# Inverses stored in one transfer, lanes stored by SyncE, gate sums copied sooner, and token halves exchanged for heads 4 to 7

**Profiler page.** One profiled execution on the slowest core, in us unless ns is written; L12 is line 12 of the kernel. 1 busy time (PEld: TensorE's weight loads), 2 busy tenths in 40 slices (PEclk: granted clock), 3 DMA queues, 4 the chain that ended last, 5 costly groups with the idle time before them and its releaser, 6 DMA issues. The chain is left out here.

```text
span 914.1 us, 19411 instructions; the slowest of 8 cores (894.7 to 914.1 us)
## 1 busy us (share of the span) xinstructions
PE 788.8 (86%) x7102; PEld 706.2 (77%) x7102; DVE 603.0 (66%) x1332; ACT 465.4 (51%) x1301; POOL 387.8 (42%) x970
## 2 busy tenths in 40 slices
PE   0487888999999999998899999579995999999994
PEld 0477777778888888887778888558763899999994
DVE  5686677768878877876767756355544566654555
ACT  2575854765566667656556452064331555543331
POOL 0540246776777877777767866571000000000000
PEclk9997999999999999999999999766997899999997
DMA  6525545543543433346535355660011855555521
GB/s 172 199 66 117 117 97 124 123 84 88 119 118 85 114 89 100 86 103 147 148 87 172 107 162 140 215 185 13 1 35 52 298 184 182 181 186 175 182 93 47
DMA packets 129832, 114.19 MB, mean 125 GB/s; under 512 B 69293, under 2 KB 111957, under 8 KB 129738
## 3 DMA queue, kind: packets, MB, share of 16 engines
q1 hardware_dynamic: 110154, 110.60, 42.3%
q10 hardware_dynamic: 19584, 2.36, 1.8%
HBM read 93.28 MB, written 21.48 MB: 126 GB/s over the span
## 5 line engine op out<-in xcount | busy, mean ns | idle before, releaser
L1677 POOL TENSOR_TENSOR a_lane_t<-a_lane_a,a_lane_n 128x60 f32<-128x60 f32 (+21 forms) x474 | 167.6, 354 | 134.0 <-DVE a_lane_n L1205 61.9
L175 PE MATMUL a_product<-a_h_hi,a_w_hi 128*128 128x384 f32 (+4 forms) x544 | 195.1, 359 | 4.6 <-ACT a_row L1432 2.8
L1679 POOL TENSOR_TENSOR a_lane_n<-a_lane_n,a_lane_t 128x60 f32<-128x60 f32 (+21 forms) x474 | 172.1, 363 | 37.2
L176 PE MATMUL a_product<-a_h_lo,a_w_hi 128*128 128x384 f32 (+4 forms) x544 | 177.8, 327 | 0.0
L177 PE MATMUL a_product<-a_h_hi,a_w_lo 128*128 128x384 f32 (+4 forms) x544 | 177.7, 327 | 0.0
L2589 DVE TENSOR_TENSOR c_w_lo<-c_raw,c_w_hi 128x1024 fp32r<-128x1024 f32 x64 | 78.5, 1226 | 63.4 <-ACT c_w_hi L2534 63.4
L175 PEld LDWEIGHTS a_product<-a_h_hi,a_w_hi 128*128 128x128 f32 x544 | 107.2, 197 | 14.4 <-ACT a_row L1432 3.5
L176 PEld LDWEIGHTS a_product<-a_h_lo,a_w_hi 128*128 128x128 f32 x544 | 107.5, 198 | 0.0
L177 PEld LDWEIGHTS a_product<-a_h_hi,a_w_lo 128*128 128x128 f32 x544 | 107.1, 197 | 0.0
L1070 DVE SCALAR_TENSOR_TENSOR a_row<-a_pre,a_taps,a_row 128x384 f32<-128x384 f32 (+2 forms) x156 | 94.2, 606 | 5.2 <-ACT a_row L1432 0.9
L2534 ACT ACTIVATE c_w_hi<-c_raw 128x1024 fp32r<-128x1024 f32 x64 | 67.5, 1054 | 44.1 <-PE c_product L177 39.5
(11 more groups left out here) (281 smaller groups left out, 1688.1 us busy)
## 6 DMA issues: line engine op xcount, KB each, us to landing
c_raw<-in_w_ff SPq DMA_DIRECT2D x64, 512.0 KB, 3.6
a_lane_a<-scratch_at_lanes SPq DMA_DIRECT2D x72, 128.0 KB, 3.3
a_x<-in_x SPq DMA_DIRECT2D x16, 512.0 KB, 4.9
a_own_landed<-in_w_own SPq DMA_DIRECT2D x10, 512.0 KB, 6.1
a_raw<-in_w_kv SPq DMA_DIRECT2D x9, 512.0 KB, 8.1
k_kc<-scratch_proj SPq DMA_DIRECT2D x18, 256.0 KB, 4.0
a_vc<-scratch_proj SPq DMA_DIRECT2D x18, 256.0 KB, 3.9
scratch_proj<-a_row SPq DMA_DIRECT2D x8, 576.0 KB, 4.1
```

Of the source, the lines that this page charges most:

```text
L175: pe.matmul(out, w_hi, x_hi, start=first, stop=False)
L176: pe.matmul(out, w_hi, x_lo, start=False, stop=False)
L1677: pool.tensor_tensor(term, left, right, ALU.mult).then_inc(s["lane_steps"], 1)
L1679: pool.tensor_tensor(here, here, term, ALU.add).then_inc(s["lane_steps"], 1)
```

**Old kernel.**

| what | value |
|---|---|
| median of 3 runs | 914.3 us (912.59 to 916.01) |
| the profiled execution's own time, and its span | 916.14 us, 914.1 us (core 7) |
| spans of the 8 cores | 894.7 to 914.1 us |
| busy share PE, PEld, DVE, ACT, POOL | 86%, 77%, 66%, 51%, 42% |
| mean granted TensorE clock of core 7 | 0.937 |

**Task.**

```python
G = jnp.cumsum(g, axis=-1)                                  # per chunk of 64 tokens and head
decay = jnp.exp(jnp.where(causal, G[..., :, None] - G[..., None, :], -jnp.inf))
A = jnp.where(strict, beta[..., :, None] * (k @ k.T) * decay, 0.0)
T = A + jnp.eye(chunk)
W = triangular_solve(T, (beta * jnp.exp(G))[..., None] * k)
U = triangular_solve(T, beta[..., None] * v)
qk, q_dec = (q @ k.T) * decay, q * jnp.exp(G)[..., None]
k_dec, g_tot = k * jnp.exp(G[..., -1:] - G)[..., None], jnp.exp(G[..., -1])

def step(S, xs):                                            # chunk after chunk
    u = U_c - W_c @ S
    o = qd_c @ S + qk_c @ u
    S = gt_c[..., None, None] * S + k_dec_c.T @ u
    return S, o
```

**Patch.** Four things. The inverses of a tile go to HBM in one transfer in place of four. The lane blocks are stored by SyncE (`to_lanes` moves there from ScalarE, ahead of `load_lanes`, whose first load is issued sooner). VectorE copies the gate sums ahead of the first inverse steps. For heads 4 to 7 the two halves of a tile's tokens are exchanged in the partitions (not in the sample tile): keys, values, queries and gates are loaded in three transfers in place of one, sums and masks follow, and the solve steps take the heads in the order 0, 4, 1, 5, 2, 6, 3, 7.

```diff
+def load_by_heads(sp, dst, src, first, signal, swapped):
+    turned = (CHUNK, 0) if swapped else (0, CHUNK)
+    sp.dma_start(dst[0:CHUNK], src[0:CHUNK, :, first:first + P]).then_inc(signal, 16)
+    for at, chunk in zip((0, CHUNK), turned):
+        sp.dma_start(dst[CHUNK:P, :, at:at + CHUNK], src[CHUNK:P, :, first + chunk:first + chunk + CHUNK]).then_inc(signal, 16)
+def early(h):
+    return slice(0, CHUNK) if h < HEADS // 2 else slice(CHUNK, P)
+def late(h):
+    return slice(CHUNK, P) if h < HEADS // 2 else slice(0, CHUNK)
+IN_TURN = (0, 4, 1, 5, 2, 6, 3, 7)
...
         def load_keys(t):
...
-            sp.dma_start(kc[:, t % 3, :, :], io["proj"][K_UNIT:K_UNIT + 4, :, t * P:t * P + P].rearrange("u p c -> p u c")).then_inc(s[f"kc_in{t % 3}"], 16)
+            load_by_heads(sp, kc[:, t % 3, :, :], io["proj"][K_UNIT:K_UNIT + 4].rearrange("u p c -> p u c"), t * P, s[f"kc_in{t % 3}"], t < SAMPLE)
...
+        def to_lanes(f):
+            sp.wait_ge(s["at_done"], by(f, 2))
+            if f >= 2:
+                sp.wait_ge(s[f"lanes_in{f % 2}"], by(f // 2 - 1, LANES_IN))
+            for b in range(BLOCKS32):
+                here = slice(b * SMALL, b * SMALL + SMALL)
+                sp.dma_start(io["at_lanes"][f % 2, b * HEADS:b * HEADS + HEADS, :, :].rearrange("h j i -> j h i"),
+                              at[f % AT_RING][here, :, here]).then_inc(s["at_out"], 16)
         def load_lanes(t):
+            if t >= 2:
+                sp.wait_ge(s["nn_out"], by(t - 2, 16))
+            sp.dma_start(lane_n[:, t % 2, :, :], io["lane_one"]).then_inc(s[f"lanes_in{t % 2}"], 16)
             sp.wait_ge(s["at_out"], by(t, 16 * BLOCKS32))
-            if t >= 2:
-                sp.wait_ge(s["nn_out"], by(t - 2, LANE_LOADS))
-            sp.dma_start(lane_n[:, t % 2, :, :], io["lane_one"]).then_inc(s[f"lanes_in{t % 2}"], 16)
...
         def store_inverses(t):
...
-            columns = io["nn_lanes"][t % 2].rearrange("(c q) l r -> q l c r", q=SHARES)
-            for q in range(SHARES):
-                sp.dma_start(columns[q], lane_n[q * LANES:q * LANES + LANES, t % 2, :, :]).then_inc(s["nn_out"], 16)
+            columns = io["nn_lanes"][t % 2].rearrange("(c q) l r -> (q l) c r", q=SHARES)
+            sp.dma_start(columns, lane_n[:, t % 2, :, :]).then_inc(s["nn_out"], 16)
...
         def solve_head(t):
...
-            for h in range(HEADS):
-                last = pe.matmul(one1[0:64, h * HD:h * HD + HD], nn[t % 2][0:64, h, :], rn[0:64, h, :], start=True, stop=True)
+            for h in IN_TURN:
+                last = pe.matmul(one1[early(h), h * HD:h * HD + HD], nn[t % 2][early(h), h, :], rn[early(h), h, :], start=True, stop=True)
...
         def carry_over(t):
...
-            for h in range(HEADS):
-                last = pe.matmul(one2[64:P, h * HD:h * HD + HD], at[t % AT_RING][0:64, h, 64:P], y_head[0:64, h, :], start=True, stop=True)
+            for h in IN_TURN:
+                last = pe.matmul(one2[late(h), h * HD:h * HD + HD], at[t % AT_RING][early(h), h, late(h)], y_head[early(h), h, :], start=True, stop=True)
...
         def solve_rest(t):
...
-            for h in range(HEADS):
-                last = pe.matmul(one1[64:P, h * HD:h * HD + HD], nn[t % 2][64:P, h, :], rn[64:P, h, :], start=True, stop=True)
+            for h in IN_TURN:
+                last = pe.matmul(one1[late(h), h * HD:h * HD + HD], nn[t % 2][late(h), h, :], rn[late(h), h, :], start=True, stop=True)
...
         def state_update(t):
...
-            for h in range(HEADS):
+            for h in IN_TURN:
...
         def take_over(t):
...
-            dve.tensor_tensor(rn[64:P, :, :], rn[64:P, :, :], heads4(one2, HD)[64:P, :, :], ALU.add).then_inc(s["low_done"], 1)
+            for h in (0, 4):
+                here = rn[late(h), h:h + 4, :]
+                last = dve.tensor_tensor(here, here, heads4(one2, HD)[late(h), h:h + 4, :], ALU.add)
+            last.then_inc(s["low_done"], 1)
...
             if t is not None:
                 update(t)
+            if ahead is not None:
+                copy_sums(ahead)
             if f:
                 first_inverse_steps(f)
             if t is not None:
                 scale_state(t)
             if p % 3 == 1:
                 gate_sums(p // 3)
-            if ahead is not None:
-                copy_sums(ahead)
...
         def copy_head(t):
...
-            act.activation(y_head[0:64, :, :], heads4(one1, HD)[0:64, :, :], ACT.Copy).then_inc(s["y_head_copied"], 1)
+            for h in (0, 4):
+                last = act.activation(y_head[early(h), h:h + 4, :], heads4(one1, HD)[early(h), h:h + 4, :], ACT.Copy)
+            last.then_inc(s["y_head_copied"], 1)
...
         def period(p):
...
-            if f is not None:
-                to_lanes(f)
             if p:
                 slot(p, 0)
```

More of the change, by code:

```diff
@@ L206, in turned_heads @@
     return bank[:, :].rearrange("p (j g c) -> p g j c", g=2, c=HD)[:, g, :, :]
+HEAD_LOADS = 48
+def load_by_heads(sp, dst, src, first, signal, swapped):
[8 more added lines that the diff above has]
+IN_TURN = (0, 4, 1, 5, 2, 6, 3, 7)
 def keys_stage(nc, ctx, io, stored, state, e_cum, kept):
@@ L255, in keys_stage @@
     y_head = u
-    work, nn_even = m.sb("work", [P, HEADS, SMALL]), m.sb("nn_even", [P, HEADS, SMALL])
+    work = m.sb("work", [P, HEADS, SMALL])
+    nn_even = work
+    upper_turned, future_turned = m.sb("upper_turned", [P, P]), m.sb("future_turned", [P, P], F32R)
     gate, beta, cum = m.sb("gate", [P, 4, SMALL]), m.sb("beta", [P, HEADS]), m.sb("cum", [P, 2, HEADS])
@@ L269, in keys_stage @@
     one1, one2 = m.ps("one1"), m.ps("one2")
+    first_future = v[2][:, 0:2, :].rearrange("p h c -> p (h c)")
     first_pick = kd[0][:, :, :].rearrange("p h c -> p (h c)").rearrange("p (j c) -> p j c", c=P)
@@ L281, in keys_stage @@
     s = {n: m.sem(n) for n in names}
-    CONST_DMAS, MORE_DMAS, ZEROED, RAWS = 4, 7, 6, 6
+    CONST_DMAS, MORE_DMAS, ZEROED, RAWS = 4, 9, 6, 6
     LANE_LOADS, LANES_IN = 16 * SHARES, 16 * (SHARES + 1)
@@ L507, in store_last_inverses @@
             sp.wait_ge(s["lane_steps"], lane_steps(SAMPLE))
-            columns = io["nn_lanes"][1].rearrange("(c q) l r -> q l c r", q=SHARES)
-            for q in range(SHARES):
-                sp.dma_start(columns[q][0:HEADS], lane_n[q * LANES:q * LANES + HEADS, 1, :, :]).then_inc(s["last_nn_out"], 16)
+            columns = io["nn_lanes"][1].rearrange("(c q) l r -> (q l) c r", q=SHARES)
+            sp.dma_start(columns, lane_n[:, 1, :, :]).then_inc(s["last_nn_out"], 16)
         def load_last_inverses():
-            sp.wait_ge(s["last_nn_out"], LANE_LOADS)
+            sp.wait_ge(s["last_nn_out"], 16)
             sp.wait_ge(s["y_full"], FIRST + 1)
@@ L537, in load_first_rows @@
             sp.wait_ge(s["low_full"], FIRST + 1)
-            sp.dma_start(kept.q0[:, :, :], io["proj"][Q_UNIT:Q_UNIT + 4, :, here].rearrange("u p c -> p u c")).then_inc(stored["first_in"], 16)
+            load_by_heads(sp, kept.q0[:, :, :], io["proj"][Q_UNIT:Q_UNIT + 4].rearrange("u p c -> p u c"), FIRST * P, stored["first_in"], True)
             sp.wait_ge(s["v_turned"], TILES)
@@ L565, in store_gates @@
             first, w = FRONT + block_first(b), block_width(b)
-            sp.dma_start(io["gates"][0:HEADS, first:first + w], gates[0:HEADS, 0:w]).then_inc(s["gate_out"], 16)
-            sp.dma_start(io["gates"][HEADS:2 * HEADS, first:first + w], gates[32:32 + HEADS, 0:w]).then_inc(s["gate_out"], 16)
+            half = HEADS // 2
+            for g in range(2):
+                for i, at_row in enumerate((g * half, SMALL + g * half)):
+                    to = (2 * g + i) * half
+                    sp.dma_start(io["gates"][to:to + half, first:first + w], gates[at_row:at_row + half, 0:w]).then_inc(s["gate_out"], 16)
         def store_rows(p):
@@ L590, in load_gate_rows @@
             b = t // BLOCK_TILES
-            sp.wait_ge(s["gate_out"], 32 * (b + 1))
+            sp.wait_ge(s["gate_out"], 64 * (b + 1))
             if t == 0:
@@ L595, in load_gate_rows @@
                 sp.wait_ge(s["gate_full"], t)
-            sp.dma_start(gate_rows[:, :], io["gates"][:, t * P:t * P + P]).then_inc(s["gate_in_done"], 16)
+            turned = (CHUNK, 0) if t < SAMPLE else (0, CHUNK)
+            sp.dma_start(gate_rows[0:HEADS, :], io["gates"][0:HEADS, t * P:t * P + P]).then_inc(s["gate_in_done"], 16)
+            for to, chunk in zip((0, CHUNK), turned):
+                from_ = t * P + chunk
+                sp.dma_start(gate_rows[HEADS:2 * HEADS, to:to + CHUNK], io["gates"][HEADS:2 * HEADS, from_:from_ + CHUNK]).then_inc(s["gate_in_done"], 16)
         def load_keys(t):
@@ L626, in store_inverses @@
                 sp.wait_ge(s["nn_in"], by(t - 2, LANE_LOADS))
-            columns = io["nn_lanes"][t % 2].rearrange("(c q) l r -> q l c r", q=SHARES)
-            for q in range(SHARES):
-                sp.dma_start(columns[q], lane_n[q * LANES:q * LANES + LANES, t % 2, :, :]).then_inc(s["nn_out"], 16)
```

(64 more changed lines are left out.)

3 lines of the change are left out of this document (2 added, 1 removed).

**Predicted.** The prediction took TensorE's own stream in the keys stage to bound the kernel. From 914.3 us it took 25 and 9 and added 7, near 887; it predicted 888 us, between 872 and 904.

**After the run.** Slower: a run takes 2.6% more time than it did.

The changed kernel takes 939.9 us (median of 6 runs), the kernel before beside it 915.15 us: a ratio of 1.0259, 95% interval 1.0225 to 1.0293. It is slower by 2.6%, where faster by 2.9% was forecast. (A few executions in which one die ran at a lower clock are left out of all ratios here.)

What follows compares the result with a forecast made beforehand.

Steps and rivals of the forecast that it cites:

- the solve steps: Three TensorE steps in two quadrants: about 0.6 us each in place of 1.14, 1.5 us a period, 25 us over 17 tiles.
- three waits: TensorE's waits for gate sums (8.9 us), inverses (7.0) and copied head (6.8): a third to a half goes, 9 us.
- what is added: Copies and decay ends split on VectorE and ScalarE, perhaps 0.4 us a period, and smaller, more numerous SyncE transfers: 7 us.
- The step that failed first: Keys stage: TensorE's stream is the chain, eighteen periods of about 26.7 us; time cut from small matmuls or waits comes off.
- The rival named in the forecast: Solve steps: opposite quadrants do not overlap, only splits and later loads remain, near 925 us; slower was given 0.06.

Runs made afterwards that it cites:

- GpSimd's run cut: Kernel before with GpSimd's steps of every tile but the first cut from 27 to 16, the last eleven inverse columns left out: 909.9 us, 0.9917.

**Why the prediction was wrong.**

The forecast was 888 us, faster by 25 us for the solve steps and 9 us for three waits, slower by 7 us for what is added. The kernel took 939.9, 2.6% more than the kernel before. Of that, undoing one thing after the other gives 1.5 points to the lane stores, 0.4 to the order on VectorE and 0.7 to the exchange and what goes with it.

**The main cause of the slowing is the move of the lane stores to SyncE.** With them alone put back on ScalarE the changed kernel took 924.45 us, 1.05% above the kernel before in place of 2.59%; with the gate sums already back in their old place, the same step took it from 2.57% to 0.66%. The forecast took the move for a gain, since ScalarE's 3.02 us at these four issues end. That is so: TensorE's wait for the head that ScalarE copies fell from 6.8 to 2.7 us. But the forecast didn't ask what stands ahead of the stores in the new queue. In the trace SyncE issues in the order of the program. Ahead of the stores come the wait for rows just stored and three value loads, so the diagonal blocks left on average 3.4 us after they were done (0.03 us before), and up to 6.0 us; the store of the previous tile's inverses comes last in the same queue and left 1.6 us after GpSimd's end (0.1 us before). VectorE then waited 36.7 us for inverses (27.2 before), and TensorE behind it. Once issued, a lane store landed no later than before (1.8 us against 2.9). The Trainium skill (DMA: Bandwidth & Descriptors, Issuing engines are not separate DMA queues) says that issuing from several engines saves only the sequencer's issue time, usually small, as all transfers run on the same DMA engines. Here the issuing engine decided more than that: the four stores take 2.0 us to issue, and their place in the queue is what cost 1.5%.

**The second cause is the order on VectorE.** Copying the gate sums ahead of the first inverse steps was to remove TensorE's 8.9 us of waiting for them. It did, and TensorE then waited 27.4 us one step later, for the values; its wait for the inverses rose from 7.0 to 18.3. So the 9 us forecast for shorter waits came true for one wait of three. The copies wait for TensorE and stand in front of the steps that start GpSimd: those came 1.8 us later. In the kernel before, this order alone gave 923.25 us, 1.1% slower. In the changed kernel, undoing it alone gave next to nothing (936.3 us), because VectorE then waited 20.6 us for lanes that SyncE had sent late; with the lane stores also back it brought 924.45 to 920.1, a step for which the intervals overlap.

**The step that failed first** is the one under all terms: that the chain in this stage is TensorE's stream, so that what is taken out of it comes off the period. The quadrants overlapped as forecast, a solve step went from 1.14 to 0.68 us (0.6 was forecast), and the state update, taken as unchanged, from 0.97 to 0.64: 1.7 us a tile. TensorE's busy time, with more matmuls for the gate sums than before, fell by 1.3. But with the lane stores and the gate sums put back, the tiles 1 to 11 took 259.8 us in place of 262.0, and the kernel was 0.66% slower, not 25 us faster. TensorE's saving turned into its own waiting: its waits grew from 1.1 to 2.3 us a tile, for the copied head, the gate sums and the inverses, which reach it by way of ScalarE, VectorE, SyncE and GpSimd. So these other ways were about as long as the stream. One sign stood in the trace before the change: VectorE waited for inverses in 15 tiles, 27.2 us, which the forecast did not weigh, since TensorE itself waited only 7.0. Which of these ways holds the period is shown in part. It is not GpSimd's run alone: cut by 10 us a tile in the kernel before, it took 1.2 us off ten tiles, and the store of the inverses then left 8.2 us after GpSimd's end, behind other transfers of SyncE. SyncE's order does hold it when transfers are added there: with GpSimd's run cut, taking the further loads of the exchange away (one transfer in place of three) gave 9.2 us in the same ten tiles.

**The transfers were under-sized.** Smaller transfers stood with the splits in a term of 7 us. With GpSimd's run cut, loading keys, values, queries and gates whole again, with nothing else changed, moved the kernel with the exchange from 1.0022 to 0.9934 of the kernel before, 0.9% or 8 us. That is as much as the whole term, for the transfers alone; with the full run of GpSimd it was not tried. VectorE's work hardly rose (20.9 against 20.7 us a tile). The Trainium skill (DMA: Bandwidth & Descriptors, Rules for kernel authors) advises one transfer over 128 partitions in place of two over halves; this pair of runs, with one in place of three, agrees.

**The rival named in the forecast**, quadrants that don't overlap, with 925 us, had the right side and the wrong reason.

What stays open: even with whole loads and GpSimd's run cut, the slowest core of the kernel with the exchange ends no sooner than that of the kernel before with the same cut (906.4 and 909.9 us, 0.9934 and 0.9917 of the kernel before), though its median core does (893.8 us, 904.6 in the kernel before on that chip; 901.2 and 906.0 for the cut alone). Why the cores lie further apart was not tried. In the stage itself most of what the solve steps still lose is seen: from 130 to 440 us TensorE waits 12.5 us for the head that ScalarE copies, now in two pieces, and 4.6 in the kernel before with the same cut. Nor was it tried why the changed kernel reaches the first inverses later (168.9 against 161.0 us; 164.0 with sums and lane stores put back). Moving the inverses' store and load ahead of the lane loads does not settle what the exchange costs: it delayed the lanes by 3.9 us and cost 64 us in the kernel before with GpSimd's run cut.

**What to carry to other kernels.**

When an engine is 95% busy, look for a second chain of about the same length before pricing a saving on the first: a short wait of another engine in nearly every period, for data that has gone through two queues, can be its sign. A transfer moved to another engine's queue takes its place behind what that queue waits for, so list what stands ahead and which consumer comes last. On an in-order engine, the step that starts a long run elsewhere goes first; a wait removed behind it may come back one step further on.

**What the runs showed of the hardware.**

- Matmuls of 64 rows and 64 columns in opposite quadrants, taken in turn, pass in 42 ns each (16 in 0.68 us), in one quadrant 71 ns (16 in 1.14 us). The Trainium skill (TensorE: Matmul & The Clock Gate, Part 3: Packing small matmuls — row/col tiling) says that small matmuls in different tiles of the array run concurrently; the trace agrees for opposite quadrants.
- Unexpected: the state update uses all 128 rows and alternates only between the two halves of the columns, and gained too, 0.97 to 0.64 us. Matmuls of 64 rows that alternate between the two halves of the rows, with all 128 columns in use, take 1.11 us for 16, about what one quadrant takes; no gain from the alternation shows there.
- TensorE's granted clock was lower where its waits were longer: 0.99 to 1.00 of full speed from 170 to 420 us before, 0.94 to 0.97 after, and 0.99 to 1.00 again with sums and lane stores put back. Between the changed kernel and that one, TensorE's busy time went from 24.6 to 23.8 us a tile, so 0.8 of the 2.1 us a tile that came back are the same matmuls taking less time.
- The same four stores land in 1.8 us (median) from SyncE's queue in the changed kernel, and in 2.9 us from ScalarE's in the kernel before.
